# Two attention mixers with the values stationary and the softmax weights moving and scaled on GpSimd

### Which function is being tuned?

```python
# fox: cum is the running sum of log-sigmoid forget gates
logits = einsum('bqhd,bshd->bhqs', q, k) * scale + cum_q - cum_k
p = masked_softmax(logits, causal)
o_b = einsum('bhqs,bshd->bqhd', p, v)
# dsa: the 128 best keys of each query by the index score, c is the shared latent
logits = (einsum('bqhr,bqkr->bqhk', q_abs, c_sel) + einsum('bqhe,bqke->bqhk', q_rot, kr_sel)) * scale
p = masked_softmax(logits, valid)
o_a = einsum('bqhk,bqkr->bqhr', p, c_sel) @ w_uv
out = concatenate([o_a, o_b]) @ w_out
```

### What was edited?

The values become the stationary operand and the transposed weights the moving one, 128 columns at a time; the two heads of a pair write the two halves of the partitions, and the four query blocks fill one bank, so the product comes out with features on partitions and the transposes of `pe_store` and the tile o_tokens go. As queries now lie along the free axis, the division by the row sum is made earlier: GpSimd scales the exponentials in place (`pool_soft`), after VectorE's reciprocal and ahead of the transposes, which now wait for `weighted` instead of `exp_done`. The dsa exponentials move to `sized_tile`, which keeps each block's tiles for four steps. In dsa the transposes stay two steps behind the logits (`TURN_LAG = 2`). Left out of the diff below: bookkeeping of semaphores, and the move of ScalarE's fox store into its own function.

```diff
@@ program
         vector_program(k)
+        pool_soft(k)
         pool_nsa(k)
...
 DSA = [("dsa", m, b) for m in range(4) for b in range(NB)]
+TURN_LAG = 2
...
@@ pe_fox_half
-    if 0 <= n - 3 < len(FOX) and FOX[n - 3][2] == NB - 1:
-        pe_store(k, n - 3, k.ch7)
...
@@ pe_fox_turn
-    pe.wait_ge(s["exp_done"], 2 * n + a + 1)
+    pe.wait_ge(s["weighted"], 2 * n + a + 1)
...
@@ pe_soft
-        if len(FOX) <= step - 2 < len(SOFT):
-            pe_soft_turn(k, step - 2)
-        if len(FOX) <= step - 3 < len(SOFT):
-            pe_soft_values(k, step - 3, k.ch6)
+        if len(FOX) <= step - TURN_LAG < len(SOFT):
+            pe_soft_turn(k, step - TURN_LAG)
+        if len(FOX) <= step - TURN_LAG - 1 < len(SOFT):
+            pe_soft_values(k, step - TURN_LAG - 1, k.ch6)
         if m < 4 and at < 2:
             pe_row(k, m, at)
-        if len(FOX) <= step - 4 < len(SOFT) and SOFT[step - 4][2] == NB - 1:
-            pe_store(k, step - 4, k.ch6)
...
@@ pe_soft_turn
-        pe.wait_ge(s["exp_done"], 2 * n + a + 1)
-        e = k.E[(2 * n + a) % 6]
+        pe.wait_ge(s["weighted"], 2 * n + a + 1)
+        e = sized_tile(k, n, b, a)
...
@@ pe_soft_values
-    pe.wait_ge(ch.emptied, ch.n)
+    if b == 0:
+        pe.wait_ge(ch.emptied, ch.n)
     for a in range(2):
         pe.wait_ge(s[f"turned{a}"], n + 1)
-        for j in range(b + 1):
-            ins = pe.matmul(ch.bank[:, a * HD:(a + 1) * HD], k.ET[a][:, j * P:(j + 1) * P],
-                            v[:, j, m * P + a * HD:m * P + (a + 1) * HD], start=j == 0, stop=j == b)
-    ch.end(ins, ("soft", n))
-
-
-def pe_store(k, n, values):
-
-    pe, s, ch = k.pe, k.s, k.ch7
+    for j in range(b + 1):
+        for a in range(2):
+            ins = pe.matmul(ch.bank[a * HD:(a + 1) * HD, b * P:(b + 1) * P], v[:, j, m * P + a * HD:m * P + (a + 1) * HD],
+                            k.ET[a][:, j * P:(j + 1) * P], start=j == 0, stop=j == b)
+    if b == NB - 1:
+        ch.end(ins, ("store", kind, m))
+    else:
+        ins.then_inc(s["valued"], 1)
+
+
+def soft_valued(k, eng, n):
+
     kind, m, b = SOFT[n]
-    pe.wait_ge(ch.emptied, ch.n)
-    if kind == "dsa":
-        pe_keep(k, ch.bank, 2)
-    pe.wait_ge(values.emptied, values.at["soft", n])
-    for j in range(NB):
-        ins = pe.transpose(ch.bank[:, j * P:(j + 1) * P], k.on[m % 2][:, j, :], k.const("ident"))
-    ch.end(ins, ("store", kind, m))
+    if b == NB - 1:
+        ch = k.ch7 if kind == "fox" else k.ch6
+        eng.wait_ge(ch.filled, ch.at["store", kind, m])
+    else:
+        eng.wait_ge(k.s["valued"], (NB - 1) * (n // NB) + b + 1)
...
@@ act_soft
-            act_exps(k, step, SOFT[step][2], "masked", "exp_done")
-        n = step - 2
+            act_exps(k, step, SOFT[step][2], "masked", "exp_done", sized_tile)
+        n = step - TURN_LAG
...
-            act_take(k, k.ch7, ("store", kind, m), k.u[:, m, :], k.ch7.bank)
+            act_take(k, k.ch6, ("store", kind, m), k.u[:, m, :], k.ch6.bank)
...
@@ dve_fox
-        k.dve.wait_ge(k.s["exp_done"], 2 * n)
-        k.inv_at = k.dve_own.link(k.dve.reciprocal(inv, total))
-    if 0 <= n - 3 < len(FOX):
-        dve_soft_out(k, n - 3, k.ch7)
+        dve_soft_inverse(k, n - 1)
...
@@ dve_soft
-            free = (s["t_done"], 2 * (step - 3) + 1, 1)
-            dve_masks(k, step, b, mask, "lg_done", "masked", free, SCALE)
-        if step - 2 >= len(FOX):
-            dve_soft_turned(k, step - 2)
-        if step - 3 >= len(FOX):
-            dve_soft_out(k, step - 3, k.ch6)
+            free = (s["t_done"], 2 * (step - 4) + 1, 1)
+            dve_masks(k, step, b, mask, "lg_done", "masked", free, SCALE, sized_tile)
+        if len(FOX) <= step - TURN_LAG < len(SOFT):
+            dve_soft_turned(k, step - TURN_LAG)
+        if len(FOX) <= step - 1 < len(SOFT):
+            dve_soft_inverse(k, step - 1)
...
@@ dve_soft_turned, dve_soft_out
+    w = P * (SOFT[n][2] + 1)
+    soft_valued(k, dve, n - 1)
+    dve.wait_ge(s["t_done"], 2 * n + 2)
+    dve.tensor_copy(k.ET[1][:, 0:w], k.bank[5][:, 0:w]).then_inc(s["turned1"], 1)
+
+
+def dve_soft_inverse(k, n):
+
+    neg, total, inv = soft_columns(k, n)
+    k.dve.wait_ge(k.s["exp_done"], 2 * n + 2)
+    k.inverse_at.append(k.dve_own.link(k.dve.reciprocal(inv, total)))
...
-        dve.tensor_tensor(by_head(k.on[m % 2][:, b, :]), by_head(ch.bank[:, 0:P]),
-                          inv.unsqueeze(2).to_broadcast([P, 2, HD]), ALU.mult).then_inc(ch.emptied, 1)
...
+def pool_soft(k):
+
+    pool, s = k.pool, k.s
+    for n, (kind, m, b) in enumerate(SOFT):
+        neg, total, inv = soft_columns(k, n)
+        tile = fox_tile if kind == "fox" else sized_tile
+        pool.wait_ge(k.dve_own.sem, k.inverse_at[n])
+        for a in range(2):
+            e = tile(k, n, b, a)
+            pool.tensor_scalar(e, e, inv[:, a:a + 1], None, ALU.mult).then_inc(s["weighted"], 1)
```

More of the change, by code:

```diff
@@ L280, in __init__ @@
         self.inverted = []
+        self.inverse_at = []
     def sb(self, name, shape, dt=F32, stack=None):
@@ L299, in signals @@
     s.new("filled6", "emptied6", "filled7", "emptied7", "roped")
-    s.new("wu_in", "ck_ready", "ki_normed", "gate_abs", "gate_log", "cum_ready", "cum_in")
+    s.new("wu_in", "ck_ready", "ki_normed", "gate_abs", "cum_in")
     s.new("idx_done", "idx_read", "idx_added")
-    s.new("lg_done", "masked", "exp_done", "t_done", "turned0", "turned1")
+    s.new("lg_done", "masked", "exp_done", "weighted", "t_done", "turned0", "turned1", "valued")
     s.new("c_lg_done", "c_masked", "c_exp_done", "c_scaled", "c_scaled_1", "c_t_done", "c_turned0", "c_turned1", "c_weighed")
@@ L1495, in act_ab_among @@
         act.wait_ge(k.act_own.sem, k.act_own.link(act.activation(a, a, ACT.Exp)))
-        act.activation(a, a, ACT.Ln, bias=1.0).then_inc(s["gate_log"], 1)
+        k.gate_log_at = k.act_own.link(act.activation(a, a, ACT.Ln, bias=1.0))
     if i == 6:
@@ L1514, in act_ab_among @@
             act_fox_step(k, fox_at(i, third))
+            act_fox_store(k, fox_at(i, third))
             if (i, third) == (10, 0):
@@ L1531, in act_fox_half, with act_fox_store @@
         act_fox_turned(k, n - 2, 1)
+def act_fox_store(k, n):
     if 0 <= n - 3 < len(FOX) and FOX[n - 3][2] == NB - 1:
@@ L1541, in act_fox_turned @@
     if n:
-        act.wait_ge(k.ch7.filled, k.ch7.at["soft", n - 1])
+        soft_valued(k, act, n - 1)
     act.wait_ge(s["t_done"], 2 * n + a + 1)
@@ L1555, in act_fox_rest @@
                 act_take(k, k.extras[q], ("k_dsa", m), k.kd[:, m, :], k.extras[q].bank)
+        act_fox_store(k, n)
         act_fox_half(k, n)
@@ L1617, in act_soft @@
         if step < len(SOFT):
-            act_exps(k, step, SOFT[step][2], "masked", "exp_done")
-        n = step - 2
+            act_exps(k, step, SOFT[step][2], "masked", "exp_done", sized_tile)
+        n = step - TURN_LAG
         if len(FOX) <= n < len(SOFT):
             w = P * (SOFT[n][2] + 1)
-            ch = k.ch6 if n > len(FOX) else k.ch7
-            act.wait_ge(ch.filled, ch.at["soft", n - 1])
+            soft_valued(k, act, n - 1)
             act.wait_ge(s["t_done"], 2 * n + 1)
             act.copy(k.ET[0][:, 0:w], k.bank[4][:, 0:w]).then_inc(s["turned0"], 1)
-        n = step - 4
+        n = step - TURN_LAG - 1
         if len(FOX) <= n < len(SOFT) and SOFT[n][2] == NB - 1:
             kind, m, b = SOFT[n]
-            act_take(k, k.ch7, ("store", kind, m), k.u[:, m, :], k.ch7.bank)
+            act_take(k, k.ch6, ("store", kind, m), k.u[:, m, :], k.ch6.bank)
 def act_c_among(k, i):
@@ L2170, in dve_ab_among @@
     if (i, slot) == (6, 1):
-        dve.wait_ge(s["gate_log"], 1)
+        dve.wait_ge(k.act_own.sem, k.gate_log_at)
         dve.wait_ge(own.sem, own.link(dve.scalar_tensor_tensor(a, z, 0.0, a, ALU.min, ALU.subtract)))
@@ L2180, in dve_ab_among @@
             own.link(dve.memset(rows, 1.0))
-        dve.memset(k.fls, 1.0).then_inc(s["cum_ready"], 1)
+        k.ones_at = own.link(dve.memset(k.fls, 1.0))
     if 4 <= i <= 8 and slot in (0, 2, 3):
@@ L2199, in dve_fox @@
     if 0 <= n - 1 < len(FOX):
-        neg, total, inv = soft_columns(k, n - 1)
-        k.dve.wait_ge(k.s["exp_done"], 2 * n)
-        k.inv_at = k.dve_own.link(k.dve.reciprocal(inv, total))
-    if 0 <= n - 3 < len(FOX):
-        dve_soft_out(k, n - 3, k.ch7)
+        dve_soft_inverse(k, n - 1)
 def dve_fox_rest(k):
@@ L2295, in dve_soft_inputs @@
     kind, m = ("dsa", 2 * j + 1) if j < 2 else ("fox", 2 * j - 3)
-    k.dve.wait_ge(k.ch7.emptied, k.ch7.at["store", kind, m])
+    ch = k.ch7 if kind == "fox" else k.ch6
+    k.dve.wait_ge(ch.emptied, ch.at["store", kind, m])
     dve_input_sums(k, lambda t: ab_source(k, t), k.us["abo"], j)
@@ L2666, in sync_program @@
         if c == CH_AB + 19:
-            sp.wait_ge(s["cum_ready"], 1)
+            sp.wait_ge(k.dve_own.sem, k.ones_at)
             for h in range(8):
```

### What did one profiled run look like?

One profiled execution on the slowest core, in us unless ns is written; L12 is line 12 of the kernel. 1 busy time (PEld: TensorE's weight loads), 2 busy tenths in 40 slices (PEclk: granted clock), 3 DMA queues, 4 the chain that ended last, 5 costly groups with the idle time before them and its releaser, 6 DMA issues.

```text
span 2294.6 us, 29663 instructions
## 1 busy us (share of the span) xinstructions
PE 2227.9 (97%) x11026; PEld 1612.0 (70%) x11026; DVE 1357.0 (59%) x3475; ACT 561.6 (24%) x1421; POOL 120.5 (5%) x143
## 2 busy tenths in 40 slices
PE   7999999999999999999999999999999999999988
PEld 6776678888888886557888888888767533343333
DVE  6777657666565657786675656767676522222224
ACT  2223332100010215773110000233573111111110
POOL 0000000000000002330000000000010011111000
PEclk9999989999999999999999999999999999999999
DMA  5211022222222321001222222222105899999997
GB/s 209 74 56 47 12 87 91 92 84 82 92 92 84 122 74 37 1 1 56 84 82 92 92 85 81 92 92 74 56 19 206 325 419 422 424 423 423 425 424 306
DMA packets 60207, 346.54 MB, mean 151 GB/s; under 512 B 9248, under 2 KB 10144, under 8 KB 42208
## 3 DMA queue, kind: packets, MB, share of 16 engines
q1 hardware_dynamic: 55360, 335.03, 38.3%
q0 software_dynamic: 3840, 6.46, 0.7%
q10 hardware_dynamic: 864, 3.15, 0.3%
HBM read 337.59 MB, written 17.30 MB: 155 GB/s over the span
## 4 chain that ended last, share of the span: by engine, by line
PE 76%; DMA 7%; DVE 3%; ACT 1%; issue 1%; SPq 0%; DVEq 0%; POOLq 0%
PE bank L624 26%; PE bank L630 7%; PE bank L645 7%; PE bank L637 7%; DMA places<-in_experts 7%; PE bank L3014 6%; PE bank L3022 3%; PE bank L613 2%; PE bank L1090 2%; PE bank L1075 2%; PE bank L1102 2%; PE bank L2974 1%; PE bank L2987 1%; PE bank L1297 1%; PE bank L966 1%
## 5 line engine op out<-in xcount | busy, mean ns | idle before, releaser
L3014 PE MATMUL bank<-places,xT 128*64 128x512 f32 x824 | 183.8, 594 | 13.5 <-DMA places<-in_experts 13.5
L3221 DVE TENSOR_SCALAR square<-bank,mt 128x256 f32<-128x256 f32 x32 | 15.5, 484 | 287.2 <-ACT rope L3126 287.2
L3014 PEld LDWEIGHTS bank<-places,xT 128*64 128x64 f32 x824 | 59.4, 137 | 132.3 <-issue 117.8
L1932 DVE TENSOR_TENSOR third<-first,bank 128x256 f32<-128x256 f32 x106 | 44.7, 421 | 151.4 <-PE bank L624 150.6
L624 PE MATMUL bank<-u,ring 128*128 128x256 f32 x540 | 130.1, 381 | 1.1 <-DVE y_ab L1966 1.1
L624 PE MATMUL bank<-h_sums,w_sum 128*128 128x256 f32 x512 | 120.9, 379 | 0.0
L624 PE MATMUL bank<-h,ring 128*128 128x256 f32 x512 | 120.9, 379 | 0.0
L624 PEld LDWEIGHTS bank<-u,ring 128*128 128x128 f32 x540 | 101.3, 190 | 17.3 <-issue 2.8
L624 PE MATMUL bank<-u_mlp,ring 128*128 128x256 f32 x480 | 113.4, 379 | 0.0
L624 PE MATMUL bank<-u_mlp_sums,w_sum 128*128 128x256 f32 x480 | 113.4, 379 | 0.0
L2625 POOL TENSOR_SCALAR exps<-exps,small,gates 128x128 f32<-128x128 f32 (+1 forms) x64 | 56.3, 880 | 987.6 <-DVE small L2431 987.6
(11 more groups left out here) (546 smaller groups left out, 4395.4 us busy)
## 6 DMA issues: line engine op xcount, KB each, us to landing
places<-in_experts SPq DMA_DIRECT2D x56, 2048.0 KB, 35.1
ring<-in_dense SPq DMA_DIRECT2D x216, 512.0 KB, 4.3
places<-in_experts SPq DMA_DIRECT2D x40, 1024.0 KB, 20.7
x<-in_experts SPq DMA_DIRECT2D x12, 1024.0 KB, 37.4
w<-in_experts SPq DMA_DIRECT2D x10, 1024.0 KB, 31.5
consts<-in_experts SPq DMA_DIRECT2D x10, 1024.0 KB, 32.2
x<-in_experts SPq DMA_DIRECT2D x4, 2048.0 KB
consts<-in_consts SPq DMA_DIRECT2D x1, 2310.5 KB, 16.7
```

The source lines that it names most:

```text
L3014: ins = k.pe.matmul(bank[a * CAP:(a + 1) * CAP, :], xT[:, kk % 4, kk // 4, :], w[:, (2 * (kk % 2) + a) * EH:(2 * (kk % 2) + a + 1) * EH], ...
```

### How fast was the old version?

| | before |
|---|---|
| median of three runs | 2297.47 us |
| the three runs | 2297.47, 2300.24, 2291.77 us |
| profiled execution, span | 2294.6 us |
| TensorE matmul busy | 2227.9 us (97%) |
| VectorE busy | 1357.0 us (59%) |
| ScalarE busy | 561.6 us (24%) |
| GpSimd busy | 120.5 us (5%) |

### What was expected?

The prediction took TensorE to set the pace in fox and a loop through several engines as possibly doing so in dsa. From 2297.5 us, less 11 for fox plus 2 for dsa, it forecast about 2288 us, range 2272 to 2306.

### Faster or slower?

About level: a run takes 0.49% more time than it did.

The kernel became slower: 2306.54 us, median of six runs (2303.87 to 2306.88), against 2296.73 us for the kernel before, measured beside it (six runs, 2291.40 to 2300.38). The ratio is 1.0049 with a 95% interval of 1.0029 to 1.0069, so it is clear of noise. The two medians lie 9.8 us apart; 0.49% of the time would be 11.3 us.

A forecast was written before the change was run, and what follows sets the result against it.

The forecast's parts named there:

- fox with 11 us gained: Fox, where TensorE sets the pace: cheaper value matmuls give 9.6 us and dropped store transposes 1.9, about 11 us gained.
- dsa with 2 us lost: The dsa stretch: almost nothing expected, but longer TensorE gaps can lower the clock for longer, taken as 2 us lost.
- the dsa loop: In dsa: values end, VectorE copies expsT and inverts, GpSimd scales two tiles, TensorE transposes and multiplies; about 3.5 us per step.
- 64 us for the stretch: The dsa stretch: 56 us for sixteen steps plus some 8 us of start and end, against 66.00 us before.
- the one pair of expsT tiles: In dsa: one pair of expsT tiles was said to tie the steps together, at about 3.5 us per step.
- the price of a scaling: GpSimd in dsa: scaling each of two tiles was put at 0.69 to 1.04 us, from rows of a later stage.
- 59 ns for a value matmul of 128 columns: Value matmuls: paired in two halves of the partitions they should cost about 59 ns instead of 119, an estimate.
- 1.9 for the store transposes: Fox: sixteen store transposes at 119 ns each go away, adding 1.9 us to the gain.
- One step of this term: Fox: its steps are long enough to hide GpSimd two steps behind, so about 11 us is gained.
- The strongest way to slower: Dsa and output projection's start: gaps keep the lower clock, stretch some 85 us, kernel 2306 us; slower by over 0.5% had 0.13.
- within 0.5%: Whole kernel: the outcome that its time stays within 0.5% of the kernel before, given a chance of 0.42.

### Why was the prediction wrong?

It forecast 2288 us, 9 us faster; the kernel took 2306.54 us, 10 us slower. The sum had two terms, fox with 11 us gained and dsa with 2 us lost. Measured from mark to mark in the profiles, fox gained 2.9 us and dsa lost 13.8.

**The main cause: the dsa loop was mis-sized.** The kernel became slower because TensorE stands waiting for GpSimd's scalings in dsa: its gaps there grew from 2.3 to 15.8 us, all of the 15.8 for GpSimd, and the clock fell with them. The prediction saw the right loop: values end, VectorE copies expsT, inverts, GpSimd scales two tiles, TensorE transposes and multiplies. It set 3.5 us per step and 64 us for the stretch, plus 2 us for the clock. Measured were 82.9 us, against 69.1 before. (The prediction read 66.00 us for the stretch before, in a window that starts 3 us behind the first dsa logits.) That this loop is the cause was shown by running it with one more step between the logits and the transposes and nothing else changed: the stretch fell to 56.7 us and the kernel from 0.49% slower to 0.46% faster than the kernel before (2281.55 us beside 2290.90), with GpSimd's work unchanged.

What ties the loop was named in part only. The prediction put it down to the one pair of expsT tiles. The kernel's text adds that VectorE takes the reciprocal of a step after the copy of the step ahead, though in the turn looked at its row sums had been ready for 5.3 us. Whether moving the reciprocal forward would have been enough was not tried.

Where the term failed: the price of a scaling was taken from single rows of a later stage, 0.69 us for 256 columns and 1.04 for 512. In dsa the means were 0.65, 0.94, 1.28 and 1.56 us for 128 to 512 columns. Two tiles in each of the four steps of a pair of heads are 8.9 us; with 0.69 us for the two narrow widths, 0.87 for 384 columns, as that part of the later stage had it, and 1.04, they would be 6.6. Over four pairs that is 9 us of scaling too few. In nine of the sixteen steps the scaling lies on the chain of waits, with 21.6 us, and there it is 6.4 us more than at those prices. The row of 1.04 us was one of the fast ones: in that same stage the mean of sixteen scalings of 512 columns was 1.26 us. But the means of that stage, 0.70, 0.70, 0.87 and 1.26 us, would have made only 7.0 us of the 8.9. The larger part of the error is that the rows were of another form, with two factors instead of one, in another stage; why that form was the cheaper one stays open. At full clock two turns of the loop, with scalings of 256 and 384 columns, took 3.25 and 4.35 us, against the 3.5 allowed for every step. When GpSimd scaled only 8 columns of each tile, all waits kept, the stretch was 62.1 us, so it is the duration that costs.

**The clock followed the wait.** The prediction allowed 2 us for the gaps lowering TensorE's clock. The granted clock of the stretch fell from 0.88 to 0.79; rows of matmuls in it took nearly twice their time, as the lower of the two levels, 1.2 GHz instead of 2.4, would make them, after TensorE had stood waiting for GpSimd in step upon step. With small matmuls put into the gaps the clock was 1.00 and the stretch 75.4 us, 7.5 less. So of the 18.9 us by which the stretch missed its 64, at most 11.4 lie in the loop at full clock (75.4 less 64; up to 3 of them may only be the later start of the prediction's window), and at least 7.5 are the clock. Not every fall of the clock came from GpSimd: the kernel before, and the kernel with one more step of lag, each fell to the lower level once in dsa, after TensorE had waited 1.4 and 2.2 us for ScalarE's copy of expsT.

**Fox: the saving per matmul was there, but smaller.** The prediction took 59 ns for a value matmul of 128 columns from a later stage, where 119 had been, and hence 9.6 us for fox, and 1.9 for the store transposes. Sixteen records, as the trace counts them (each of these float32 matmuls is two records, so the 160 per mixer are 80 matmuls), went from 1.90 to 1.09 us, 51 ns each instead of 60. One step of this term held: TensorE waited nowhere in fox for GpSimd. But fox ended only 2.9 us earlier. The timelines show what was left out. First, the kernel before, around sixteen value records, then the kernel with one more step of lag, whose fox code is that of the change and whose clock stayed at 1.00 there:

```profile
...
233.40 0.33 PE L822 MATMUL bank<-consts,y_ab 128*128 128x128 f32 x1
233.57 1.90 PE L966 MATMUL bank<-v_fox,expsT 128*128 128x64 f32 x16
235.30 1.08 PE L717 MATMUL bank<-y_ab,consts 128*128 128x512 f32 x2
...
```

```profile
...
230.26 0.33 PE L823 MATMUL bank<-consts,y_ab 128*128 128x128 f32 x1
230.52 1.09 PE L967 MATMUL bank<-expsT,v_fox 128*64 128x128 f32 x16
231.55 1.13 PE L720 MATMUL bank<-y_ab,consts 128*128 128x512 f32 x2
...
```

From their start to that of the next matmul the values hold TensorE 1.73 us before and 1.03 after. For 4, 8 and 12 records it is 0.39, 0.84 and 1.29 us before, and 0.37, 0.59 and 0.81 after, so the narrowest block saves next to nothing. That is 1.45 us for a pair of heads, where the prediction had 2.4. And the transposes ahead hold it about 0.1 us longer each time (0.17 before, 0.26 after in these rows), so 1.05 us per pair is left, 4.2 for fox. The Trainium skill, "TensorEngine Tiling (Array Packing)", section "Key Properties", says that changing the tiling mode drains TensorE; the 0.1 us agrees with it, but no run here set that apart from other reasons. The store transposes held TensorE 0.44 to 0.53 us for each pair, 2.0 in all. Against that, at the end of fox TensorE came to the last values 1.43 us after it started the transposes, 0.44 before: the new order takes the two heads in turn and so waits for both copies of expsT, where the old one multiplied with the first head while the second was still copied. 4.2 + 2.0 - 1.0 is 5.2 us, and the kernel with more lag did reach its dsa logits 4.7 us before the kernel before. In the profile of the change the clock took the rest, as the two windows from 210 to 224 us show, the change first, then the one with more lag:

```profile
...
210.00:224.00 14.00, 12.34 (x68) 7.52 (x69) 13.11 (x41) 4.58 (x13) 6.38 (x4) 0.88 0.18 61
...
```

```profile
...
210.00:224.00 14.00, 12.33 (x78) 7.91 (x78) 13.73 (x46) 5.71 (x17) 6.51 (x5) 1.00 0.20 62
...
```

A granted clock of 0.88 instead of 1.00 cost it about 1.8 us, and 2.9 us remained. Why the clock fell in the one and not in the other, with the same fox code and a wait of 1.7 us for VectorE just before in either, stays open. Of the five kernels with this fox code the profiles of two show the fall and those of three a clock of 1.00, so it does not follow from the code.

**The strongest way to slower was named with nearly the right time.** It put the stretch at 85 us and the kernel at 2306 us if the gaps kept nearly all of dsa and the start of the output projection at the lower clock, and gave slower 0.13. Half of its mechanism happened: the clock fell for less than half of dsa (a mean of 0.79 between levels of 0.5 and 1), the output projection started at 1.00, and the rest of the time was GpSimd's. So the near hit of that 2306 us is partly luck. The range ended at 2306 us; the kernel lies half a microsecond above it, and its ratio, 1.0049, just inside "within 0.5%", which had 0.42.

### What carries over to other kernels?

When work moves to an idle engine, ask how many steps ahead its result is wanted: with 35 us of scaling on GpSimd the stretch grew by 13.8 us at a lag of two steps, and at three it was 12.4 us shorter than in the kernel before, whose lag was two. Look also at what stands ahead of a link in its engine's program, for an input that is ready may still have to wait its turn. Price a link of a loop by rows of the same form where there are any, and by the mean of them, not by one row: here 0.69 to 1.04 us became 0.94 to 1.56 for the same widths. And count a gap of TensorE twice, once for the wait and once for the matmuls that may run at the lower clock after it.

### What did the runs show of the hardware?

GpSimd's scaling of dsa's tiles by one factor per row took 0.355 us for 8 columns, 0.65 for 128 and 1.56 for 512, some 0.3 us for each further 128. The longer form with two factors took it 0.87 us for 384 columns in a later stage, less than the 1.28 of the form with one. VectorE scaled a tile of 512 columns by two factors in 0.56 us in that stage. The Trainium skill, "GPSIMD Engine Reference", section "Engine selection", puts operations of one input at roughly line rate on GpSimd; these rows do not agree, and the rows decide. From transposes over all 128 columns of the array to value matmuls in two halves of it, TensorE was held about 0.1 us longer each time than from the same transposes to the value matmuls of before.

A gap of the same length did not always bring the lower clock. After a wait of 1.0 us for VectorE, in work that no experiment changed, the clock stayed at 1.00 in the kernel before and fell to a mean of 0.76 over the window around it in the kernel with one more step of lag.
